# Four runs of tiles instead of three, the inputs' stores issued by ScalarE, and the first pair's loads moved to the memory stage

## The chip, the cores and the metric

One core of one Trainium2 chip. The metric is the device time of one launch in microseconds; lower is better.

## What is computed

One inference step of a one-layer encoder, all in float32. 1024 prompt rows and 32 sample rows of width 1024 go through it. Cut to what matters:

```python
h = rmsnorm(x)
z = h @ w_in                       # 2720 columns: c_q 384, c_kv 256, k_r 32, d_q, d_k, d_v, m_q 512 each
q = rmsnorm(c_q) @ w_uq            # 8 heads of 96, the last 32 columns rotated
k, v = c_kv @ w_uk, c_kv @ w_uv    # c_kv normed, k_r rotated
o_a = mla_attend(q, k, k_r, v)             # chunk-causal, chunks of 64
o_b = rmsnorm(diff_attend(d_q, d_k, d_v))  # two softmax maps per head with ALiBi
o_m = mem_attend(m_q, mem_k, mem_v)        # 256 memory rows
merged = sum(sigmoid(h @ w_gate_j + b_j) * (o_j @ w_br_j) for j in "abm")
x = x + merged @ w_o
t = rmsnorm(x)
scores = (t @ peer_wq) . subkeys           # 8 heads, 2 x 128 keys
idx, g = top16 of the 16 x 16 sums of the two top16 lists, softmax of the best
x = x + sum_k g_k * gelu(peer_u[idx_k] . t) * peer_v[idx_k]   # 8 heads x 16 rows a token
y = rmsnorm(x)
```

The sample rows also attend to 128 cached rows. Outputs are y and the new rows of the caches.

## The kernel before

The rows are cut into nine tiles: 0 to 7 of 128 prompt rows each, and the sample (tile 8, 32 rows). `RUNS` groups them into spans that go through the dense stages together: (0, 1, sample), (2, 3, 4), (5, 6, 7). A span needs the keys of all earlier tiles, so the attend stage of span 2 reads up to eight key blocks of 128.

Each span passes the stages inputs, memory (span 0 alone), attend, merge, out and score. **inputs** (`inputs_sp`, `inputs_pe`, `inputs_act`, `inputs_dve`) norms and turns x, streams w_in through two buffers in ten chunks (`load_w_in`, each load waits for the products of the chunk two before), and puts latents, keys, queries and values away in DRAM scratch; the queue of SP issues all loads and all these stores in one order. **memory** does the memory rows' keys and values and the cached ones (`memory_loads`, `memory_sp`). **attend** runs jobs (pair of heads g, kind mla, diff or mem, head u, tile t), 60 per span of three tiles: scores, maximum, exp, turn, weighting with values. Keys, queries and values of a pair are loaded again for each g into single buffers (`load_mla`, `load_keys`, `load_values`), when the pair before is done with them; in span 0 even the first pair's loads start only once the stage is open. **merge** has 24 units (`D_UNITS`) of 8 + 4 matmuls with the span's rows as moving columns, with w_gate and w_br streamed through three buffers. **out** multiplies with w_o and norms, **score** makes the expert scores, with peer_wq streamed through two buffers. Every span loads all weights again. `open_stage` lets SP open a stage once PE, ScalarE and VectorE have left the one before and SP's own waits at its end are over.

Beside this runs the **expert stream**. For each of 66 groups (tile, head), 16 slots: GpSimd gathers 128 rows of peer_u and, V_LAG = 48 slots later, 128 rows of peer_v (`gather`, L659, 512 KB each); VectorE takes the dot product (L1894) and ranks the next group in four pieces (`rank`), ScalarE does gelu and spreads weights, PE adds four slots' rows into y_sum (`weigh_rows`, L2060). One slot is one step, 1108 of them after a prelude of 6. A group can only start when its tile has been scored.

GpSimd's gathers are in an order of their own. PE, ScalarE and VectorE weave steps and dense ticks into one order each (`weave`), and `plan` says how many steps stand ahead of each dense tick:

```python
first = PRELUDE + TOPK * FIRST[sp.place] - 24
goal = 2 * HEADS + 10 if sp.i == 0 else first + GOAL        # GOAL = 24 + 4 * TOPK
turn = min(first, done + int((goal - done) * dense / (dense + scoring))) if sp.i else 0
```

`FIRST[place]` is the first group of the span's first tile. So a span's steps up to its score stage end at `first`, and some 88 more are placed beside its 16 score ticks; span 0 has none before its score stage and 26 in it. Within a part the steps are spread by the costs in `ticks`.

Names in the profile: A_ belongs to inputs, B_ to memory, C_ to attend, D_ to merge, E_ to out, F_ to score, G_ to the experts. L808 are the inputs' products, L796 and L1323 transposes, L1305 attend's scores, L1560 and L1564 merge's matmuls, L1646 those of out, L1749 and L1760 those of score. L589 is `open_stage`.

## Time and profile before

| | |
|---|---|
| median of 3 runs | 4283.67 us (4277.94 to 4287.48) |
| profiled execution | 4299.65 us, its span 4297.9 us |
| PE busy | 2824.4 us, 66% |
| DVE busy | 2352.2 us, 55% |
| ACT busy | 841.8 us, 20% |
| POOL busy | 2380.8 us, 55% |
| gathers on the software queue | 1107.43 MB, 68.9% of the 16 DMA engines' span |
| loads and stores on SP's queue | 244.23 MB, 17.2% |
| those on ScalarE's queue | 22.56 MB, 1.7% |

Busy time is time in which an engine works on instructions; matmuls overlap their weight loads (PEld). The clock is the share of TensorE's full 2.4 GHz that was granted. The DMA share is the mean busy share of the core's 16 DMA engines. Times in a trace count from the span's start. No engine is busy throughout, so the page as a whole doesn't name a bound; it has to be read by stage.

### The profile page before, as it was taken

The page shows a single profiled execution, that of the slowest core. Times are in us where ns is not written, and L with a number is a line of the kernel's source. Part 1 is how long each engine was busy: PE and PEld are TensorE (multiplying, and loading weights), DVE is VectorE, ACT ScalarE, POOL GpSimd, SP SyncE. Part 2 cuts the span into 40 slices and gives each one's busy share as a digit, 9 for nine tenths or more (in the row PEclk, how much of TensorE's full clock was granted, in tenths as well). Part 3 has the DMA queues.
Part 4 walks back from the last instruction along what each step waited for, and adds up shares of the span by engine and source line. Part 5 has one row for each costly group of instructions (what it writes and reads, how often), then busy time and mean ns, then how long its engine had stood idle before and what let it go on. Part 6 is the DMA issues. An engine that isn't in the chain of part 4 may idle for free.

```text
span 4297.9 us, 38861 instructions
## 1 busy us (share of the span) xinstructions
PE 2824.4 (66%) x12071; PEld 1493.4 (35%) x12071; DVE 2352.2 (55%) x6012; ACT 841.8 (20%) x1881; POOL 2380.8 (55%) x2148
## 2 busy tenths in 40 slices
PE   7979987867779965568677778987454332333234
PEld 4657754544445422234444444533121000000000
DVE  1132146567765555646378776654566656656650
ACT  1253002234421110112133342111011001000000
POOL 1000023557756456756367676653777777777774
PEclk9968998977779987789767788988686555555555
DMA  6334376989999999989899999997999999999997
GB/s 219 107 95 142 124 251 227 345 330 372 371 350 394 351 354 337 384 302 390 298 334 345 333 372 379 380 346 291 344 380 377 365 370 355 371 369 368 361 367 262
DMA packets 542876, 1376.70 MB, mean 320 GB/s; under 512 B 50672, under 2 KB 248880, under 8 KB 542672
## 3 DMA queue, kind: packets, MB, share of 16 engines
q0 software_dynamic: 304128, 1107.43, 68.9%
q1 hardware_dynamic: 223328, 244.23, 17.2%
q10 hardware_dynamic: 15216, 22.56, 1.7%
q8 instruction: 99, 1.62, 0.2%
q14 instruction: 105, 0.86, 0.1%
HBM read 1320.44 MB, written 53.59 MB: 320 GB/s over the span
## 4 chain that ended last, share of the span: by engine, by line
PE 31%; POOL 24%; issue 14%; DMA 12%; DVE 10%; ACT 3%; DVEq 3%; another core or an unknown queue 2%; SPq 1%; ACTq 0%; POOLq 0%
POOL G_v_rows L659 13%; POOL G_u_rows L659 11%; PE scores L1560 6%; PE scores L808 6%; DMA G_v_rows<-in_peer_v,G_idxT 5%; PE y_sum L2060 4%; DVE G_u_rows L1894 3%; PE scores L1564 3%; PE scores L1646 3%; PE scores L1749 2%; PE scores L1305 2%; DMA A_w_in<-in_w_in 1%; DMA scratch_dkT<-A_dkT 1%; PE o L1340 1%
## 5 line engine op out<-in xcount | busy, mean ns | idle before, releaser
L659 POOL DMA_INDIRECT G_v_rows<-in_peer_v,G_idxT x1056 | 1194.6, 1131 | 781.8 <-PE y_sum L2060 425.2
L659 POOL DMA_INDIRECT G_u_rows<-in_peer_u,G_idx x1056 | 1171.6, 1109 | 753.6 <-issue 312.7
L1894 DVE CUSTOM_DVE_ANT_0 G_u_rows<-G_u_rows,G_h 128x1024 f32<-128x1024 f32 x1056 | 1274.1, 1221 | 522.3 <-DMA G_u_rows<-in_peer_u,G_idx 478.6
L2060 PE MATMUL y_sum<-G_v_rows,G_zw 128*32 128x512 f32 x4224 | 770.4, 867 | 951.2 <-DMA G_v_rows<-in_peer_v,G_idxT 943.7
L2060 PEld LDWEIGHTS y_sum<-G_v_rows,G_zw 128*32 128x32 f32 x4224 | 152.5, 139 | 1447.3 <-issue 1444.1
L808 PE MATMUL scores<-A_w_in,A_hT 128*128 128x256 f32 (+2 forms) x864 | 226.9, 423 | 43.3 <-DMA A_w_in<-in_w_in 35.9
L1560 PE MATMUL scores<-D_hT,D_w_gate 128*128 128x384 f32 (+1 forms) x768 | 237.8, 463 | 0.0
L808 PEld LDWEIGHTS scores<-A_w_in,A_hT 128*128 128x128 f32 x864 | 171.7, 202 | 97.0 <-DMA A_w_in<-in_w_in 37.1
L621 POOL MEMSET G_zw<- 128x1024 f32 x2 | 1.9, 963 | 359.9 <-SPq L589 359.9
L1323 PE MATMUL turn<-ident,C_probs 128*128 128x128 f32 x635 | 139.7, 338 | 90.6 <-ACT C_pT L1404 56.5
L1560 PEld LDWEIGHTS scores<-D_hT,D_w_gate 128*128 128x128 f32 x768 | 144.2, 190 | 96.3 <-issue 21.2
L1794 DVE COPY F_sc<-scores 128x256 f32<-128x256 f32 (+1 forms) x72 | 29.4, 422 | 233.7 <-PE scores L1760 173.7
L1323 PEld LDWEIGHTS turn<-ident,C_probs 128*128 128x128 f32 x635 | 89.1, 175 | 185.0 <-issue 89.7
L2017 ACT ACTIVATE G_gelus<-G_dots 128x16 f32<-128x16 f32 x66 | 14.2, 216 | 669.6 <-DVEq L1898 497.1
L1391 ACT ACTIVATE C_probs<-C_probs,C_ntop 128x128 f32<-128x128 f32 (+5 forms) x144 | 104.8, 729 | 185.3 <-DVEq L1465 131.3
L808 PE MATMUL scores<-A_hT,A_w_in 128*128 128x384 f32 x384 | 135.3, 508 | 8.1 <-issue 8.1
L1593 DVE TENSOR_TENSOR D_part<-D_gate,scores 128x384 f32<-128x384 f32 (+1 forms) x48 | 25.0, 521 | 209.4 <-ACT D_gate L1579 126.4
L1749 PE MATMUL scores<-h2T,F_w_q 128*128 128x384 f32 (+1 forms) x384 | 127.5, 492 | 17.8 <-DMA F_skT<-scratch_skT 17.8
L1404 ACT ACTIVATE C_pT<-turn 128x512 f32<-128x512 f32 (+3 forms) x216 | 102.6, 475 | 164.4 <-PE turn L1323 96.4
L1305 PE MATMUL scores<-C_k_diff,C_q_diff 32*128 32x512 f32 (+4 forms) x416 | 109.1, 634 | 39.0 <-DVE C_ntop L1462 26.9
L1305 PE MATMUL scores<-C_k_mla,C_q_mla 104*128 104x512 f32 (+4 forms) x208 | 101.3, 608 | 45.1 <-SPq L589 32.6
L1749 PE MATMUL scores<-h2T,DF_w 128*128 128x384 f32 (+1 forms) x384 | 125.2, 485 | 2.3 <-issue 2.0
(278 smaller groups left out, 3894.9 us busy)
## 6 DMA issues: line engine op xcount, KB each, us to landing
A_w_in<-in_w_in SPq DMA_DIRECT2D x24, 1024.0 KB
D_w_gate<-in_w_gate SPq DMA_DIRECT2D x24, 1024.0 KB
G_u_rows<-in_peer_u,G_idx POOLq DMA_INDIRECT x1056
G_v_rows<-in_peer_v,G_idxT POOLq DMA_INDIRECT x1056
DF_w<-in_w_gate SPq DMA_DIRECT2D x12, 1024.0 KB
DF_w<-in_peer_wq SPq DMA_DIRECT2D x12, 1024.0 KB
F_w_q<-in_peer_wq SPq DMA_DIRECT2D x12, 1024.0 KB
G_sc<-scratch_sc ACTq DMA_DIRECT2D x66, 128.0 KB
```

What stands on the lines that cost most here:

```text
L659: pool.indirect_dma_start(out=buf[:, :], out_offset=None, in_=table, in_offset=bass.IndirectOffsetOnAxis(ap=rows, axis=0)).then_inc(signal ...
L808: last = pe.matmul(self.ps_m[n % 4][:, 0:width], lhs[c], rhs[c], start=(c == 0), stop=(c == len(lhs) - 1))
L1305: last = pe.matmul(self.ps_s[(slot + k) % 2][:, c:c + n], lhs, rhs, start=True, stop=True)
L1323: last = pe.transpose(ps_t[at % banks][0:w, b - c:b - c + P], probs[:, b:b + w], ident[:, :])
L1391: act.activation(probs[:, 0:keys], src[:, 0:keys], ACT.Exp, bias=m["ntop"][:, col:col + 1], scale=-1.0 if kind == "diff" else 1.0, accum_o ...
L1404: last = act.activation(m["pT"][j % 2][:, c:c + full], src[:, 0:full], ACT.Copy)
L1560: pe.matmul(gates[:, 0:n], m["w_gate"][b][:, c, block], m["hT"][:, c, :], start=(c == 0), stop=(c == DC - 1))
L1564: last = pe.matmul(branch[:, 0:n], m["w_br"][b][:, c, block], m["oT"][:, 4 * b + c, :], start=(c == 0), stop=(c == 3))
L1646: last = pe.matmul(self.ps_s[t % 2][0:r, 512 * half:512 * half + 512], mergedT[:, c, t * P:t * P + r], m["w_o"][c][:, 512 * half:512 * hal ...
L1749: last = pe.matmul(self.ps_m[k % 2][:, 0:n], w[:, c, j * P:(j + 1) * P], m["h2T"][:, c, :], start=(c == 0), stop=(c == DC - 1))
L1894: dve.tensor_tensor_reduce(out=self.u_rows[slot][:, :], in0=self.u_rows[slot][:, :], in1=self.h2[t % 2][:, :], scale=1.0, scalar=0.0, op0= ...
L2060: last = pe.matmul(self.ps_y[32 * c:32 * (c + 1), cols], self.zw[b % 2][:, lo:lo + 32], self.v_rows[(4 * quad + c) % SLOTS_G][:, cols], st ...
```

## The change

`RUNS` becomes (0), (1, 2), (3, 4, sample), (5, 6, 7). With it, code that took two tiles in a span for granted (norms of x, roots) now asks for the number.

The stores of the inputs stage (vm, kT, qT, dqT, mqT, dk, dv, dkT) leave SP's order and are issued by ScalarE, each right behind the copy that fills its buffer. SP keeps the loads, the hT store, ckv and krope, and the masks.

The first pair's mla and diff loads of span 0 are issued when the memory stage opens, before its stores (`first_heads`); the buffers of span 0's attend stage are placed above the inputs' weights for that. The wait for the memory stage's stores moves from its end to behind the opening of attend. Loads of cached keys and values are functions of their own (`load_cached_keys`, `load_cached_values`, `first_cached`), which matter for a first span with the sample in it; here `cached` is 0.

```diff
-RUNS = ((0, 1, SAMPLE), (2, 3, 4), (5, 6, 7))
+RUNS = ((0,), (1, 2), (3, 4, SAMPLE), (5, 6, 7))
...
+            above_weights = self.top + DC * SPANS[0].width + Q_LORA // P * HEADS * QK + 2 * KV_LORA // P * BR
+            with ExitStack() as inner:
+                self.pad(inner, "C_over_weights", above_weights, sb)
+                self.C.append(self.attend_memory(inner, SPANS[0], sb))
...
+                above_attend = 0
+                if sp.i:
+                    with ExitStack() as ctx:
+                        self.pad(ctx, f"C_over_hT{sp.i}", above_hT, sb)
+                        self.C.append(self.attend_memory(ctx, sp, sb))
+                        above_attend = self.top
...
         for name, u in o.units:
-            own = sp.own(u // 2 if name in ("dk", "dv") else u % nt)
+            own = sp.own(u % nt)
             if (name, u) == ("dv", 0):
                 self.masks_stored(eng) if i == 0 else self.first_keys(eng, sp)
             if name == "lat":
                 eng.wait_ge(self.a_lat, self.nt0[i] + u + 1)
                 eng.dma_start(s["ckv"][own, :], m["kv"][u][:, 0:KV_LORA]).then_inc(self.a_kv_out, 16)
                 eng.dma_start(s["krope"][own, :], m["krr"][:, u, :]).then_inc(self.a_kv_out, 16)
-            elif name == "ups":
-                taken(("v", u))
-                eng.dma_start(s["vm"][own, :], m["v_sb"][:, :]).then_inc(self.a_v_out, 16)
-            elif name == "heads":
-                turned(("kT", 2 * u + 1))
-                eng.dma_start(s["kT"].rearrange("c p n -> p c n")[0:QK, :, own], m["kT"][0:QK, :, :]).then_inc(self.a_k_out, 16)
-                turned(("qT", 2 * u + 1))
-                eng.dma_start(s["qT"].rearrange("c p n -> p c n")[0:QK, :, sp.lo + u * P:sp.lo + (u + 1) * P], m["qT"][0:QK, :, :]).then_inc(self.a_q_out, 16)
-            elif name in ("dq", "mq"):
-                taken((name, u))
-                k = (4 if name == "mq" else 0) + u
-                eng.dma_start(s[name + "T"][u, :, sp.cols], m["flat"][k % 2][:, 0:sp.width]).then_inc(self.a_flat_out[k % 2], 16)
-                if u % 2:
-                    self.load_w_in(eng, sp, 4 + 2 * (name == "mq") + u // 2)
-            elif name in ("dk", "dv"):
-                t, half = divmod(u, 2)
-                taken((name, u))
-                if half:
-                    eng.dma_start(s[name][own, :], m["row"][t][:, :]).then_inc(self.a_row_out, 16)
-                if name == "dk" and t == nt - 1:
-                    self.load_w_in(eng, sp, 8 + half)
-            else:
-                turned(("dkT", u))
-                eng.dma_start(s["dkT"].rearrange("c p n -> p c n")[:, :, own], m["dkT"][:, :, :]).then_inc(self.a_dkT_out, 16)
+            elif name in ("dq", "mq") and u % 2:
+                self.load_w_in(eng, sp, 4 + 2 * (name == "mq") + u // 2)
+            elif name == "dk" and u // 2 == nt - 1:
+                self.load_w_in(eng, sp, 8 + u % 2)
...
+        def copied(key):
+            act.wait_ge(self.a_turn_out, self.a_turn0[i] + o.turn[key] + 1)
+
+        def taken(key):
+            act.wait_ge(self.a_act, self.a_act0[i] + o.taken[o.mm[key]])
...
+                taken(("v", u))
+                act.dma_start(s["vm"][own, :], m["v_sb"][:, :]).then_inc(self.a_v_out, 16)
...
+                copied(("kT", 2 * u + 1))
+                act.dma_start(s["kT"].rearrange("c p n -> p c n")[0:QK, :, own], m["kT"][0:QK, :, :]).then_inc(self.a_k_out, 16)
+                copied(("qT", 2 * u + 1))
+                act.dma_start(s["qT"].rearrange("c p n -> p c n")[0:QK, :, sp.lo + u * P:sp.lo + (u + 1) * P],
+                              m["qT"][0:QK, :, :]).then_inc(self.a_q_out, 16)
...
+                taken((name, u))
+                act.dma_start(s[name + "T"][u, :, sp.cols], m["flat"][k % 2][:, 0:sp.width]).then_inc(self.a_flat_out[k % 2], 16)
...
+                if half:
+                    taken((name, u))
+                    act.dma_start(s[name][own, :], m["row"][t][:, :]).then_inc(self.a_row_out, 16)
...
+                copied(("dkT", u))
+                act.dma_start(s["dkT"].rearrange("c p n -> p c n")[:, :, own], m["dkT"][:, :, :]).then_inc(self.a_dkT_out, 16)
...
+        self.first_heads(eng, sp)
...
-        eng.wait_ge(self.b_stored, 16 * 8)
...
+    def load_cached_keys(self, eng, sp, buf, top, src, c, signal):
+        eng.dma_start(buf[0:top, sp.keys:sp.keys + PAST], src[c, :, CACHE:CACHE + PAST]).then_inc(signal, 16)
...
+    def load_mla_values(self, eng, sp, g, cached=True):
+        m, s = self.C[sp.i], self.s
+        self.load_values(eng, sp, m["v_mla"], s["vm"], g, self.c_vmla)
+        if sp.sample and cached:
+            self.load_cached_values(eng, sp, m["v_mla"], s["vm"][CACHE:CACHE + PAST, :], g, self.c_vmla)
+
+    def load_diff(self, eng, sp, g, cached=True):
+        m, a, s = self.C[sp.i], self.a, self.s
+        eng.dma_start(m["q_diff"][:, :], s["dqT"][g, :, sp.cols]).then_inc(self.c_diff, 16)
+        self.load_keys(eng, sp, m["k_diff"], P, s["dkT"], g, self.c_diff, cached)
+        self.load_values(eng, sp, m["v_diff"], s["dv"], g, self.c_diff)
+        if sp.sample:
+            self.load_cached_values(eng, sp, m["v_diff"], a["cache_diff_v"], g, self.c_diff)
+
+    def first_heads(self, eng, sp):
+
+        for u in range(2):
+            self.load_mla(eng, sp, 0, u, False)
+        self.load_mla_values(eng, sp, 0, False)
+        self.load_diff(eng, sp, 0, False)
+
+    def first_cached(self, eng, sp):
+        m, s = self.C[sp.i], self.s
+        for u in range(2):
+            self.load_cached_keys(eng, sp, m["k_mla"][u], MASKED, s["kT"], u, self.c_cached)
+        self.load_cached_values(eng, sp, m["v_mla"], s["vm"][CACHE:CACHE + PAST, :], 0, self.c_cached)
+        self.load_cached_keys(eng, sp, m["k_diff"], P, s["dkT"], 0, self.c_cached)
...
-                if g or i == 0:
+                if g:
                     self.load_mla(eng, sp, g, u)
             if g:
                 eng.wait_ge(self.c_weighed, done + o.last["mla"] + 1)
-            if g or i == 0:
-                self.load_values(eng, sp, m["v_mla"], s["vm"], s["vm"][CACHE:CACHE + PAST, :], g, self.c_vmla)
             if g:
+                self.load_mla_values(eng, sp, g)
                 eng.wait_ge(self.c_weighed, done + o.last["diff"] + 1)
-            eng.dma_start(m["q_diff"][:, :], s["dqT"][g, :, sp.cols]).then_inc(self.c_diff, 16)
-            self.load_keys(eng, sp, m["k_diff"], P, s["dkT"], g, self.c_diff)
-            self.load_values(eng, sp, m["v_diff"], s["dv"], a["cache_diff_v"], g, self.c_diff)
+            if g or i:
+                self.load_diff(eng, sp, g)
+            else:
+                eng.wait_ge(self.b_stored, 16 * 8)
+                if sp.sample:
+                    self.first_cached(eng, sp)
```

## Rows read from the trace of the kernel before

**Rows 1.** By stage: length, busy PE, PEld, DVE, ACT, POOL (instructions), clock, DMA, GB/s.

```profile
0.00:183.00 183.00, 154.53 (x583) 107.11 (x583) 26.27 (x84) 35.06 (x69) 12.72 (x34) 0.95 0.58 184
...
235.00:368.00 133.00, 111.08 (x491) 83.22 (x491) 58.39 (x257) 81.80 (x316) 0.00 (x0) 0.64 0.28 80
368.00:516.00 148.00, 144.97 (x603) 113.53 (x603) 20.99 (x47) 17.94 (x38) 1.85 (x2) 0.99 0.42 136
516.00:564.00 48.00, 44.40 (x120) 18.09 (x120) 11.67 (x15) 4.38 (x10) 0.00 (x0) 0.99 0.44 161
564.00:671.00 107.00, 85.29 (x352) 62.97 (x352) 58.14 (x166) 11.77 (x27) 32.96 (x27) 0.88 0.82 284
671.00:885.00 214.00, 165.98 (x671) 108.08 (x671) 110.97 (x309) 44.54 (x89) 97.64 (x85) 0.90 0.87 307
885.00:1247.00 362.00, 264.62 (x1332) 144.13 (x1332) 284.86 (x762) 150.17 (x377) 244.43 (x217) 0.73 0.96 355
1247.00:1466.00 219.00, 214.94 (x813) 112.67 (x814) 118.51 (x290) 36.41 (x56) 134.50 (x120) 0.99 1.03 380
1466.00:1554.00 88.00, 69.25 (x232) 31.22 (x234) 52.64 (x125) 13.06 (x25) 40.63 (x39) 0.90 0.85 323
1554.00:1860.00 306.00, 165.84 (x682) 75.69 (x675) 169.07 (x415) 29.95 (x56) 203.66 (x176) 0.74 0.98 358
1860.00:2113.00 253.00, 185.70 (x799) 113.37 (x797) 114.82 (x324) 45.60 (x91) 123.06 (x115) 0.86 0.92 340
2113.00:2643.00 530.00, 396.21 (x2067) 221.52 (x2068) 403.92 (x966) 202.71 (x427) 356.16 (x314) 0.76 0.94 344
2643.00:2876.00 233.00, 220.03 (x819) 113.96 (x818) 129.84 (x313) 41.46 (x63) 140.84 (x127) 0.96 1.01 371
2876.00:2970.00 94.00, 64.62 (x219) 28.17 (x218) 54.12 (x129) 12.97 (x24) 41.00 (x38) 0.84 0.82 308
2970.00:3257.00 287.00, 164.49 (x688) 75.16 (x687) 156.81 (x395) 27.21 (x51) 196.89 (x168) 0.79 0.95 350
3257.00:4298.00 1041.00, 332.23 (x1488) 63.26 (x1488) 572.55 (x1408) 77.47 (x148) 754.43 (x690) 0.56 0.96 356
```

**Rows 2.** Waits of PE, 2970 to 3257: total us, times, longest.

```profile
PE y_sum L2060 <- DMA G_v_rows<-in_peer_v,G_idxT: 105.0, 14, 18.4
```

**Rows 3.** Waits in span 2's attend, 2113 to 2643, of PE, DVE and POOL.

```profile
PE y_sum L2060 <- DMA G_v_rows<-in_peer_v,G_idxT: 16.3, 7, 4.8
...
DVE G_u_rows L1894 <- DMA G_u_rows<-in_peer_u,G_idx: 12.4, 8, 3.9
...
POOL G_v_rows L659 <- PE y_sum L2060: 78.6, 15, 17.0
```

**Rows 4.** L2060 (y_sum) alone by stretch: length, PE busy, PEld busy, clock, DMA.

```profile
885.00:1247.00 362.00, 76.25 (x432) 14.55 (x432) 0.73 0.96 355
1247.00:1466.00 219.00, 30.78 (x256) 7.00 (x256) 0.99 1.03 380
...
2113.00:2643.00 530.00, 114.97 (x640) 21.61 (x640) 0.76 0.94 344
```

**Rows 5.** The chain that ended last, 60 to 120 us: start, length, what.

```profile
70.61 14.44 DMA scratch_dqT<-A_flat
```

**Rows 6.** PE's timeline as span 0's attend begins: start, length, idle before.

```profile
238.64 0.76 PE L1305 MATMUL scores<-C_k_mla,C_q_mla 104*128 104x128 f32 x2 [12.47 <-DMA C_k_mla<-scratch_kT]
```

**Rows 7.** PE's timeline in the memory stage: start, length.

```profile
194.05 0.60 PE L1099 MATMUL turn<-ident,B_mn 128*128 128x128 f32 x4
194.49 0.60 PE L1099 MATMUL o<-ident,B_mn 128*128 128x128 f32 x4
```

**Rows 8.** SP's timeline in span 1's inputs: start, length of issue.

```profile
812.06 12.96 SPq L734 DMA_DIRECT2D scratch_qT<-A_qT  x1
```

**Rows 9.** Waits of PE in span 2's inputs, 1860 to 2113.

```profile
PE scores L808 <- DMA A_w_in<-in_w_in: 21.6, 2, 14.4
```

**Rows 10.** ScalarE's issues of one line: ns min/median/max, first and last start.

```profile
L1948 ACTq DMA_DIRECT2D G_sc<-scratch_sc x66: 325/327/357, 586.6 to 4077.6; - x66
```

More of the change, by code:

```diff
@@ L179, in __init__ @@
         self.k_in = 48 if sp.sample else 16
+        self.cached = 16 if sp.sample and sp.i == 0 else 0
         self.mems = 1 + sp.sample
@@ L274, in memory @@
                 first = sb(outer, f"DF_w{sp.i}", [P, DC, 2 * P]), sb(outer, f"DF_w_br{sp.i}", [P, 4, 2 * P])
-                with ExitStack() as ctx:
-                    self.pad(ctx, f"C_over_hT{sp.i}", above_hT, sb)
-                    self.C.append(self.attend_memory(ctx, sp, sb))
-                    above_attend = self.top
+                above_attend = 0
[4 more added lines that the diff above has]
+                        above_attend = self.top
                 with ExitStack() as ctx:
@@ L501, in counts @@
         self.c_turn0 = sums([o.turns for o in C_OF])
-        self.c_mla0 = sums([PAIRS * (16 + o.k_in) for o in C_OF])
-        self.c_vmla0 = sums([PAIRS * o.k_in for o in C_OF])
-        self.c_diff0 = sums([PAIRS * (16 + 2 * o.k_in) for o in C_OF])
+        self.c_mla0 = sums([PAIRS * (16 + o.k_in) - o.cached for o in C_OF])
+        self.c_vmla0 = sums([PAIRS * o.k_in - o.cached for o in C_OF])
+        self.c_diff0 = sums([PAIRS * (16 + 2 * o.k_in) - o.cached for o in C_OF])
         self.c_mem0 = sums([PAIRS * (16 + 32 * o.mems) for o in C_OF])
@@ L710, in inputs_sp @@
             self.memory_loads(eng)
-        def turned(key):
-            eng.wait_ge(self.a_turn_out, self.a_turn0[i] + o.turn[key] + 1)
-        def taken(key):
-            n = o.mm[key]
-            eng.wait_ge(self.a_act, self.a_act0[i] + o.taken[n])
         for name, u in o.units:
-            own = sp.own(u // 2 if name in ("dk", "dv") else u % nt)
+            own = sp.own(u % nt)
             if (name, u) == ("dv", 0):
@@ L899, in take @@
             act.activation(dst, src, ACT.Copy, scale=scale).then_inc(self.a_act, 1)
+        def copied(key):
+            act.wait_ge(self.a_turn_out, self.a_turn0[i] + o.turn[key] + 1)
+        def taken(key):
+            act.wait_ge(self.a_act, self.a_act0[i] + o.taken[o.mm[key]])
         if i == 0:
-            self.take_root(act, sp, 0)
-            self.take_root(act, sp, 1)
+            for t in range(min(2, nt)):
+                self.take_root(act, sp, t)
         for t in range(nt):
@@ L911, in inputs_act @@
         for name, u in o.units:
+            own = sp.own(u // 2 if name in ("dk", "dv") else u % nt)
             if name == "lat":
@@ L1002, in inputs_dve @@
             self.before_norms(dve, sp)
-            self.norm_x(dve, sp, 0)
-            self.norm_x(dve, sp, 1)
+            for t in range(min(2, nt)):
+                self.norm_x(dve, sp, t)
         for t in range(nt):
@@ L1208, in banks, with load_keys, load_values @@
         return [self.ps_t[:, :], self.ps_y[:, 0:512]], [self.ps_o[:, :], self.ps_y[:, 512:D]]
-    def load_keys(self, eng, sp, buf, top, src, c, signal):
-        parts = [(0, 0, sp.keys)] + [(sp.keys, CACHE, PAST), (sp.keys + PAST, SEQ, DEC)] * sp.sample
-        for lo, src_lo, n in parts:
-            eng.dma_start(buf[0:top, lo:lo + n], src[c, :, src_lo:src_lo + n]).then_inc(signal, 16)
-    def load_values(self, eng, sp, buf, rows, cache, g, signal):
+    def load_keys(self, eng, sp, buf, top, src, c, signal, cached=True):
+        eng.dma_start(buf[0:top, 0:sp.keys], src[c, :, 0:sp.keys]).then_inc(signal, 16)
+        if sp.sample:
+            eng.dma_start(buf[0:top, sp.keys + PAST:sp.keys + SAMPLE_KEYS], src[c, :, SEQ:TOK]).then_inc(signal, 16)
+            if cached:
+                self.load_cached_keys(eng, sp, buf, top, src, c, signal)
+    def load_cached_keys(self, eng, sp, buf, top, src, c, signal):
+        eng.dma_start(buf[0:top, sp.keys:sp.keys + PAST], src[c, :, CACHE:CACHE + PAST]).then_inc(signal, 16)
+    def load_values(self, eng, sp, buf, rows, g, signal):
         cols = slice(g * P, (g + 1) * P)
@@ L1285, in scores @@
                 if kind == "mla":
-                    pe.wait_ge(self.c_mla[u], self.c_mla0[i] + (g + 1) * (16 + o.k_in))
+                    pe.wait_ge(self.c_mla[u], self.c_mla0[i] + (g + 1) * (16 + o.k_in) - o.cached)
                 elif kind == "diff":
-                    pe.wait_ge(self.c_diff, self.c_diff0[i] + (g + 1) * (16 + 2 * o.k_in))
+                    pe.wait_ge(self.c_diff, self.c_diff0[i] + (g + 1) * (16 + 2 * o.k_in) - o.cached)
                 else:
                     pe.wait_ge(self.c_mem, self.c_mem0[i] + (g + 1) * (16 + 32 * o.mems))
+            if t == SAMPLE and o.cached and g == 0:
+                pe.wait_ge(self.c_cached, 64)
             q = slice(sp.tiles.index(t) * P, (sp.tiles.index(t) + 1) * P)
```

15 lines of the change are left out of this document (9 added, 6 removed).

## The prediction

> **What bounds the kernel now.** Read the table by stage first [rows 1]. Two streams are woven into every engine's order: the dense stream (inputs, memory, attend, merge, out, score for each span of tiles), and the expert stream of 1108 steps, each with one gather of peer_u, one of peer_v 48 steps later, a dot product on VectorE and a quarter of a y_sum matmul group on PE. The plan fixes how many steps stand ahead of each dense tick, so the time splits into three parts: until span 1 opens (671 us, 26 steps), spans 1 and 2 with their steps (1189 and 1397 us), and the tail of 372 steps after the last score (1041 us, 2.80 us a step).
>
> Second, ask of each stage who waits for whom. In the tail and in a score stage the steps set the pace: in 2970 to 3257, PE waited 105 us for gathered rows [rows 2] while 87 steps went by, 3.3 us each. In the attend stage it is the other way round. The DMA share reads 0.94 there [rows 1], but PE waited only 16 us and DVE only 12 us of 530 for gathered rows, while POOL stood 79 us because PE had not yet used the rows that lay ready [rows 3]. So attend is bound by the chain PE, DVE, ACT, in which the steps are passengers. A merge is plain PE: 214.9 of 219 us busy, clock 0.99 [rows 1].
>
> **How much a step costs in a dense-bound stage.** Attend without steps (span 0) took 133 us for 111 us of PE work, a factor of 1.2. Take the y_sum part [rows 4] from the PE time of spans 1 and 2: 264.6 - 76.3 = 188.3 and 396.2 - 115.0 = 281.2 us of dense work, for 111 and 158 steps. With 1.2 x dense + b x steps, 362 and 530 us both give b = 1.22 us. 0.94 x dense + 1.68 x steps fits these two spans as well (364 and 530), and its price of a step is near DVE's busy time in the tail, 572.6 us for the 321 dots left there, 1.78 each [rows 1]. Either way a step taken out of attend gives back 1.2 to 1.7 us, not the 2.8 us that it costs where gathers set the pace. In a merge it gives back 30.8 us / 64 steps = 0.48 us [rows 4].
>
> **The change, part by part.** It is a new cut of tiles, ScalarE issuing the inputs' stores (26 per span of three tiles: eight flat rows and six per tile), and the first pair's loads moved beside the memory stage. The plan formula (same goals, new FIRST) gives these steps for inputs, attend, merge, out, score. Before: 52, 111, 64, 16, 88 (span 1) and 55, 158, 67, 17, 87 (span 2). After: 19, 34, 24, 7, 88 (tiles 1, 2), then 40, 79, 36, 13, 87 (3, 4, sample), then 37, 107, 45, 12, 87 (5, 6, 7). The total beside dense work stays 715 and the tail stays 372, so the tail is again 1041 us. But three score stages of 87 steps now take 262 steps instead of 175, and the dense work of one more round of weights is added.
>
> *Until span 1 opens*, now for tile 0 alone:
> - inputs: by the shapes 22 MB of weights and memory data must come in; at the 284 GB/s of stretch 564 to 671 that is 77 us, plus some 16 us before the first product and 4 us for the last stores: 97 (was 183). That the memory loads hold up what is queued behind them shows in the chain: a store took 14.4 us at 70.6 [rows 5]; on ACT's queue this store no longer stands behind them, but the w_in chunks still do. Bounds 85 and 115.
> - memory 52, as now (183 to 235).
> - attend: 20 jobs instead of 60 at 133/60 = 2.2 us is 44, and with one tile per head the loads of the next pair are no longer covered by the other tiles' jobs: some 4 us for each of 4 pairs, 60. The preload takes off most of the 12.5 us that PE waited for the first keys [rows 6]: 50 (was 133). SP's wait for the memory stage's stores moves behind the opening; only the first q_mem, k_mem and v_mem loads are queued behind it, and they are wanted four jobs later. Bounds 40 and 65.
> - merge: PE does four 128-column transposes in 0.44 us [rows 7], so 0.11 us an instruction and 24 x 24 x 0.11 = 63 us; the weights are 18.9 MB and 1.5 MB of w_o, 72 us at 284 GB/s, and 8 us for the first: 80 (was 148). This stage turns from PE-bound to load-bound.
> - out: one projection of 14 us and the norm chain, 24 (was 48). Score with the first 26 steps: 79 (was 107), since 20 gathers at 1.5 us and the chain to the first rank stay. Bounds 65 and 95.
> Sum 382 us, against 671: 289 us earlier. Bounds 345 and 425.
>
> *Inputs of the three spans.* Without steps 183 - 16 = 167 us; 214 and 253 us with 52 and 55 steps make 1.2 us a step. For 384 columns: 167 + 40 x 1.2 = 215 and 167 + 37 x 1.2 = 211; two tiles 114 + 23 = 137. The stores: SP stood 13 us over one qT store [rows 8] and PE waited 21.6 us for w_in in the second inputs stage [rows 9]. With the stores gone from SP's order these loads leave earlier. ACT pays 0.33 us per issue, a length that 66 loads hold even in the tail [rows 10], so 26 issues are 9 us spread over a stage in which ACT is 45 of 253 us busy; queued behind them are evacuations that PE waits for, and the tail's gelu. I take 7 to 10 us off per stage: 130 + 205 + 205 = 540. Bounds: no relief, 563; every w_in wait gone and PE at its busy time, 470.
> The Trainium skill (DMA: Bandwidth & Descriptors, "Issuing engines are not separate DMA queues") says that transfers from any issuing engine run on the same 16 DMA engines and that spreading them only saves issue time, usually small. By that rule the relief is nothing but SP's issue time; no run here shows it yet, and with none at all the sum would be 23 us more.
>
> *Attend.* Dense PE work per job grows with key blocks: 188.3/60 = 3.1 us at 4 blocks on average, 281.2/60 = 4.7 at 7. That makes 94 us for tiles 1, 2 and 176 for 3, 4, sample. With (1.2, 1.22): 154 + 308 + 468 = 930. With (0.94, 1.68): 145 + 298 + 444 = 887. I take the middle, 908.
> *Merge.* 188 us of PE at 384 columns is 125 at 256; span 0 measured 140 at 288. With 0.5 us a step: 137 + 158 + 211 = 506.
> *Out.* 48 us for 2.25 tiles without steps, 88 and 94 with 16 and 17: about 1.9 us a step. 56 + 73 + 83 = 212.
> *Score.* Step-bound, so narrower matmuls give nothing: 300 + 300 + 287 = 887 (306 and 287 now).
> Sum 3053 us where 1189 + 1397 = 2586 stood: 467 more.
>
> Total 382 + 3053 + 1041 = 4476, with 1.75 us outside the span 4478, against the profiled 4299.65: 178 us or 4.1% more. The median of the runs is 0.4% under the profiled time, so 4461 us. The earlier start (289 us) is real, but it buys time only if the steps are the scarce thing. Of the 540 steps that rode beside inputs, attend, merge and out, 87 move into a third score stage: they give back some 1.2 us each and cost 3.3 there, and the third round of dense work comes on top.
>
> **Rivals.**
> *The steps are the scarce thing everywhere* (faster). For it: DMA share 0.92 to 0.98 in nearly all of 885 to 3257. Against it: [rows 3]. Then spans 1 to 3 take 715 steps at (1189 + 1397)/715 = 3.62 us, 2588, and one more round of weights, by the shapes 47 MB, at the 350 GB/s of the last score stage 134 us: 382 + 2722 + 1041 = 4145, 4131 in the median's scale. It decides if attend of the last span falls below some 370 us.
> *Dense stages run at PE's pace once gathers and stores get out of their way* (slower, but less). Inputs 470 and attend at 1.2 x dense + 0.72 x steps (y_sum alone), 661 + 158 = 819: 159 us less than forecast, 4303. Against it: DVE, 76% busy in attend, pays 1.7 us a step. With part of it, 4303 to 4390.
> *Span 0 does not shrink.* If loads for one tile are latency-bound everywhere, span 1 opens at 425, and stores on ACT hold up evacuations by 9 us a stage: 4461 + 43 + 27 = 4530.
> *The preload does nothing*, as the first scores wait for something else: 10 us, inside the range.
>
> **How the numbers follow.** Forecast, 4390 to 4550: 0.66. Dense at PE's pace, 4303 to 4390: 0.18. Steps scarce, 4130 to 4275: 0.11. Over 4550: 0.05. The range is 4325 to 4550. Measurement can tell about 0.2% (9 us) from no change: faster 0.12, within 0.02, slower 0.86.
>
> **What would show it.** Span 1's w_uq load near 382 us (345 to 425). Merge of span 0 near 80 us with DMA share over 0.8. The last span's attend at 440 to 470 us with 107 steps, DMA share under 0.9 and POOL waiting for PE; at 370 us the first rival has won. Three score stages of 285 to 300 us each. Last score's end near 3435, tail 1041. Inputs near 205 us, with w_in waits under 10 us. The prediction is wrong if a step costs more than 2.5 us in attend, or if score stages with 256 or 288 columns fall below 250 us.

## The result, and the profile after

| | before | after |
|---|---|---|
| median of 8 runs | 4288.95 us (4277.94 to 4303.74) | 4475.21 us (4464.31 to 4493.41) |
| ratio | | 1.0432, 95% interval 1.0410 to 1.0454 |
| profiled span | 4297.9 us | 4485.8 us |
| span 1 opens | 671.4 us | 399.6 us |
| inputs, attend, merge and out of all later spans, steps in them | 1993 us, 540 | 2160 us, 453 |
| the later score stages, steps in them | 589 us, 175 | 874 us, 262 |
| tail, 373 steps (1114 less 26 and 715; the 372 given so far is one short) | 1044.5 us | 1052.5 us |

The change makes the kernel 4.3% slower. The last four lines add up to the difference of the spans: 272 us won by the early start, 167 lost in the dense stages, 285 in a third score stage, 8 in the tail: 188. (Stage lengths here and below run from SP's opening of one stage to the next; the tail begins with the last score matmul.)

The table by stage, kernel after. Columns as in [rows 1]. Span 0's attend, merge and score; span 1's attend; then all of span 3 and the tail:

```profile
148.00:205.00 57.00, 34.20 (x136) 25.84 (x136) 21.47 (x104) 34.72 (x120) 0.03 (x1) 0.51 0.37 109
205.00:278.00 73.00, 69.26 (x577) 68.69 (x577) 11.58 (x40) 10.10 (x25) 1.82 (x2) 0.94 0.80 260
...
304.00:400.00 96.00, 47.49 (x284) 44.58 (x283) 51.88 (x151) 9.37 (x26) 30.45 (x28) 0.71 0.86 301
...
527.00:695.00 168.00, 123.37 (x520) 73.44 (x518) 107.27 (x332) 76.41 (x228) 66.40 (x65) 0.64 0.72 243
...
2229.00:2433.00 204.00, 175.63 (x736) 111.11 (x737) 82.49 (x242) 41.70 (x83) 81.20 (x79) 0.92 0.89 318
2433.00:2860.00 427.00, 333.55 (x1844) 198.47 (x1843) 316.88 (x737) 192.11 (x406) 236.67 (x215) 0.80 0.87 307
2860.00:3074.00 214.00, 211.57 (x768) 114.08 (x768) 99.89 (x246) 33.64 (x51) 95.64 (x90) 0.99 0.89 309
3074.00:3145.00 71.00, 59.91 (x185) 26.54 (x186) 34.21 (x79) 10.71 (x20) 29.90 (x27) 0.90 0.85 316
3145.00:3435.00 290.00, 158.12 (x657) 74.10 (x655) 158.46 (x397) 28.71 (x53) 184.54 (x160) 0.76 0.91 331
3435.00:4486.00 1051.00, 329.80 (x1504) 63.52 (x1504) 575.68 (x1412) 77.47 (x148) 771.04 (x693) 0.59 0.96 354
```

The last span holds the same three tiles in both kernels. Its attend fell from 530 to 427 us with 107 steps instead of 158, and the DMA share from 0.94 to 0.87. Its score stage and the tail look as in [rows 1].

Waits in that attend, first group, and in the last score stage, second group (engine, what it waited with, for whom: total us, times, longest):

```profile
POOL G_v_rows L667 <- PE y_sum L2101: 126.4, 19, 10.8
...
PE turn L1364 <- ACT C_pT L1445: 28.8, 19, 5.0
```

```profile
PE y_sum L2101 <- DMA G_v_rows<-in_peer_v,G_idxT: 97.5, 9, 17.5
```

In attend POOL stood 126 us behind PE where it stood 79 [rows 3], and PE has no wait for gathered rows at all. In the score stage PE stood 97.5 us for them, as in [rows 2]. The two kinds of stage are limited by different things, as before, and the change moved 87 steps from the first kind to the second.

PE's first score matmul of span 0's attend, and the w_in wait of span 3's inputs:

```profile
147.25 0.71 PE L1346 MATMUL scores<-C_k_mla,C_q_mla 104*128 104x128 f32 x4 [3.64 <-SPq L597]
```

```profile
PE scores L789 <- DMA A_w_in<-in_w_in: 5.9, 1, 5.9
```

The preload took the wait for the first keys from 12.47 us [rows 6] to 3.64, and what is left is for SP's opening. The wait for w_in is 5.9 us instead of 21.6 [rows 9]; the first experiments tell how much of that is the cut and how much the stores.

### The profile page after: what moved, and what is told of

Its sections match the earlier page's. It is cut to its first block, busy times and chain, and to the rows that moved or that the text cites. A ratio compares the mean times of both kernels' runs of the same rounds, so it can differ in the third digit from the quotient of the medians.

```text
span 4485.8 us, 41230 instructions
## 1 busy us (share of the span) xinstructions
PE 2844.7 (63%) x13031; PEld 1613.5 (36%) x13031; DVE 2360.8 (53%) x6078; ACT 869.1 (19%) x1954; POOL 2363.8 (53%) x2148
## 4 chain that ended last, share of the span: by engine, by line
PE 32%; POOL 24%; issue 13%; DMA 11%; DVE 8%; ACT 4%; another core or an unknown queue 3%; DVEq 2%; SPq 2%; ACTq 1%; PEldq 0%; POOLq 0%; PEld 0%
POOL G_v_rows L667 13%; POOL G_u_rows L667 12%; PE scores L1601 7%; PE scores L789 7%; PE y_sum L2101 4%; PE scores L1605 4%; DMA G_v_rows<-in_peer_v,G_idxT 2%; DVE G_u_rows L1935 2%; PE scores L1346 2%; PE o L1381 2%; PE scores L1687 2%; DMA A_w_in<-in_w_in 1%; PE scores L1790 1%; PE turn L1364 1%
## 5 line engine op out<-in xcount | busy, mean ns | idle before, releaser
L667 POOL DMA_INDIRECT G_v_rows<-in_peer_v,G_idxT x1056 | 1181.0, 1118 | 1131.4 <-PE y_sum L2101 772.5
L1601 PE MATMUL scores<-D_hT,D_w_gate 128*128 128x128 f32 (+3 forms) x1024 | 242.3, 390 | 7.2 <-DMA D_w_br<-in_w_br_b 7.2
L1601 PEld LDWEIGHTS scores<-D_hT,D_w_gate 128*128 128x128 f32 x1024 | 175.2, 191 | 73.6 <-issue 14.2
L789 PEld LDWEIGHTS scores<-A_w_in,A_hT 128*128 128x128 f32 x864 | 169.5, 199 | 78.4 <-DMA A_w_in<-in_w_in 18.1
L789 PE MATMUL scores<-A_hT,A_w_in 128*128 128x384 f32 (+2 forms) x512 | 140.8, 434 | 34.9 <-issue 17.9
L1790 PE MATMUL scores<-h2T,F_w_q 128*128 128x128 f32 (+3 forms) x512 | 137.7, 433 | 33.8 <-DMA F_skT<-scratch_skT 33.8
L1790 PE MATMUL scores<-h2T,DF_w 128*128 128x128 f32 (+3 forms) x512 | 130.2, 417 | 20.8 <-DMA DF_w_br<-scratch_skT 19.2
L1634 DVE TENSOR_TENSOR D_part<-D_gate,scores 128x128 f32<-128x128 f32 (+3 forms) x64 | 27.5, 429 | 211.5 <-ACT D_gate L1620 178.7
L1432 ACT ACTIVATE C_probs<-C_probs,C_ntop 128x512 f32<-128x512 f32 (+6 forms) x144 | 104.9, 729 | 173.0 <-DVEq L1506 128.6
L1601 PE MATMUL scores<-D_hT,DF_w 128*128 128x128 f32 (+3 forms) x512 | 129.2, 409 | 14.0 <-DMA D_hT<-scratch_hT 10.3
L1508 DVE TENSOR_REDUCE C_ntop<-scores 128x1 f32<-128x256 f32 (+7 forms) x108 | 65.6, 608 | 130.8 <-PE scores L1346 111.7
```

What stands on the lines that cost most here:

```text
L667: pool.indirect_dma_start(out=buf[:, :], out_offset=None, in_=table, in_offset=bass.IndirectOffsetOnAxis(ap=rows, axis=0)).then_inc(signal ...
L789: last = pe.matmul(self.ps_m[n % 4][:, 0:width], lhs[c], rhs[c], start=(c == 0), stop=(c == len(lhs) - 1))
L1432: act.activation(probs[:, 0:keys], src[:, 0:keys], ACT.Exp, bias=m["ntop"][:, col:col + 1], scale=-1.0 if kind == "diff" else 1.0, accum_o ...
L1601: pe.matmul(gates[:, 0:n], m["w_gate"][b][:, c, block], m["hT"][:, c, :], start=(c == 0), stop=(c == DC - 1))
L1790: last = pe.matmul(self.ps_m[k % 2][:, 0:n], w[:, c, j * P:(j + 1) * P], m["h2T"][:, c, :], start=(c == 0), stop=(c == DC - 1))
```

## The experiments

The edits are to the kernel after, unless the text says otherwise. Ratios are to the kernel before, run on the same chip.

### The parts one by one

`cut_alone` is the kernel before with the new `RUNS` and what the one tile needs; SP issues the stores, and the first pair loads in attend. `old_cut` is the kernel after with the old runs.

```diff
 cut_alone (kernel before)
-RUNS = ((0, 1, SAMPLE), (2, 3, 4), (5, 6, 7))
+RUNS = ((0,), (1, 2), (3, 4, SAMPLE), (5, 6, 7))
 old_cut (kernel after)
-RUNS = ((0,), (1, 2), (3, 4, SAMPLE), (5, 6, 7))
+RUNS = ((0, 1, SAMPLE), (2, 3, 4), (5, 6, 7))
```

> The kernel before with the new cut of tiles only; SP still issues the inputs' stores, and the first pair's loads of span 0 start when attend opens. My theory: the cut makes the whole loss, and the two other parts give back about 30 us (three inputs stages shorter by 7 to 10 us each and some 10 us at the first attend). So 4510 us, ratio 1.05 against the kernel before, inputs stages at 135, 215, 211 us. Rival (stores on ScalarE make the loss by holding up its evacuations): below 4440 us.

> The changed kernel with the old three spans (0, 1, sample), (2, 3, 4), (5, 6, 7): ScalarE issues the stores and the first pair is loaded beside the memory stage. My theory: a small gain, 4289 less 10 us at the first attend, less 10 to 20 us in span 0's inputs and 7 to 10 us in each of the two others, about 4250 us (ratio 0.99). Rival (ScalarE's issues hold up evacuations under full queues): at or above 4289 us, inputs of spans 1 and 2 at 219 and 254 us or longer.

Measured: cut_alone 4506.87 us, ratio 1.0468 (1.0432 to 1.0505); old_cut 4301.75 us, ratio 0.9980 (0.9959 to 1.0001). The cut alone makes the whole loss. The other two parts together are worth about 0.2% in the old cut (4250 us was expected, so this missed) and some 0.3% in the new one, both at the edge of what can be measured.

The inputs stages of the three later spans took 126.8, 210.2 and 203.0 us in cut_alone and 127.0, 209.5 and 203.2 us in the kernel after: no relief from stores on ScalarE. The Trainium skill (DMA: Bandwidth & Descriptors, "Issuing engines are not separate DMA queues") says that issuing from several engines saves only the time of issuing, usually small; in the new cut these stages agree. PE's w_in wait in the last inputs stage of cut_alone (2254 to 2458), then of old_cut (1863 to 2100):

```profile
PE scores L808 <- DMA A_w_in<-in_w_in: 4.7, 1, 4.7
```

```profile
PE scores L789 <- DMA A_w_in<-in_w_in: 6.9, 1, 6.9
```

So each of the two alone takes the wait of 21.6 us down: the cut (37 steps beside this stage instead of 55) to 4.7, and the stores with the old cut and the old 55 steps to 6.9. In the old cut the wait in span 1's inputs fell as well, from 14.4 to 8.8, and the two stages got shorter by 6 and 17 us (213.3 and 237.1 against 219.3 and 254.1). So there the stages are relieved, which fits the 13 us that one store had held SP [rows 8], but the median of the whole shows no more than 0.2%; span 1's attend took 373.6 us in old_cut and 357.1 before. Done to the new cut, which has little w_in wait left, the same move gives nothing. The preload: in the new cut memory took 47.5 against 53.2 us and attend 57.4 against 58.3, 6.6 us less; in the old cut memory 47.0 against 52.9 but attend 143.1 against 138.8.

### What a step costs beside dense work

`no_ride` places no step beside inputs, attend, merge and out; all wait for the score stages. The same work is done.

```diff
-            turn = min(first, done + int((goal - done) * dense / (dense + scoring))) if sp.i else 0
+            turn = done
```

> The changed kernel with no expert step placed beside inputs, attend, merge and out of spans 1 to 3; they all stand in the score stages (172, 255 and 288 steps). It measures the dense stages alone. Theory (steps are passengers of a chain that is bound by dense work): the last span's attend takes 337 us if the pair (1.2 x dense, 1.22 a step) holds and 264 us if (0.94, 1.68) holds; inputs of the last span 167 us, merges 125, 140, 188 us; the whole 5200 to 5400 us, since 452 steps then cost 2.8 to 3.3 us each with nothing beside them. Rival (the gathers' transfers bound these stages): attend falls below 200 us and the whole stays within 100 us of 4475 us.

Measured: 5289.69 us, one run. The table by stage, kernel no_ride, last span: inputs, attend, merge, then score with 288 steps:

```profile
2647.00:2812.00 165.00, 147.93 (x576) 103.20 (x577) 18.21 (x68) 30.91 (x62) 5.27 (x6) 0.96 0.50 162
2812.00:3128.00 316.00, 287.81 (x1427) 207.64 (x1428) 134.28 (x264) 167.30 (x359) 0.00 (x0) 0.75 0.16 48
3128.00:3318.00 190.00, 188.07 (x579) 110.24 (x577) 21.93 (x40) 15.70 (x26) 0.00 (x0) 0.99 0.31 100
3371.00:4197.00 826.00, 327.58 (x1438) 108.80 (x1437) 490.55 (x1236) 75.07 (x142) 607.16 (x542) 0.67 0.97 362
```

Alone, attend runs at PE's pace: 288 of 316 us busy, DMA share 0.16. All dense stages of the three spans take 1715 us without steps and 2160 with 453: 445 / 453 = 0.98 us a step. In the score stages 172, 255 and 288 steps took 492, 763 and 826 us, 2.9 us a step. Against the kernel after, the score stages gained 1208 us for these 453 steps (2.67 each), the dense stages lost 445 and the tail gained 38: 801 of the 802 us between the two spans. A step moved out of the dense stages costs 1.7 us on balance, the tail left out; why the tail grew with the same steps in it is open.

The last attend stages of the kernels that end with the tiles 5, 6, 7 give the price's form. Length by number of steps: 0 steps 317 us, 107 steps 427, 158 steps 530, and in kernels further down 124 steps 457 and 180 steps 563, 567 and 571. Runs with the same steps differ here by up to 9 us (cut_alone took 419 with 107). Up to 107 steps one costs 1.03 us, from 107 to 158 about 2.0, from 158 to 180 1.5 to 1.9. The price is not constant; the steps beyond some 107 cost about twice as much as those below. Over all four dense stages of these tiles it is the same: 724 us with no step, 916 with 201 (0.95 each), 1111 with 297, so that the last 96 cost 2.0 each.

### Which part of a step it is

`half_gather` moves 2 KB for each index instead of 4 KB. It reads the table as half rows, so they are not the halves of the rows that were meant, and the other half of the buffers is zero; its sums are thus other ones, but every gather is there with half its bytes. `half_dot` gathers all, but leaves half of each dot product out.

```diff
 half_gather
-        pool.indirect_dma_start(out=buf[:, :], out_offset=None, in_=table,
+        pool.indirect_dma_start(out=buf[:, 0:D // 2], out_offset=None, in_=table.rearrange("e (h d) -> (e h) d", h=2),
 half_dot
-  out=self.u_rows[slot][:, :], in0=self.u_rows[slot][:, :], in1=self.h2[t % 2][:, :],
+  out=self.u_rows[slot][:, 0:D // 2], in0=self.u_rows[slot][:, 0:D // 2], in1=self.h2[t % 2][:, 0:D // 2],
```

> The changed kernel with gathers of 512 instead of 1024 columns (256 KB each; the other half of each buffer is zero, so half of the experts' dot products and sums is left out). Everything else stays. Theory (inputs, attend, merge, out are bound by the dense chain, score stages and tail by the gather stream): the last span's attend stays at 427 us within 15 us, merges within 5 us. In score stages and tail a step falls from 2.9 us to 2.5 us if GpSimd's own 0.94 us + 0.3 us a gather takes over from the transfers, so the tail is 930 us. Rival (shared transfers slow the dense stages down): attend of the last span falls by over 40 us.

> The changed kernel with each dot product over 512 instead of 1024 columns (half of the sum is left out; gathers stay whole), which takes some 0.56 us of VectorE's 1.7 us a step. Theory (a step's price beside attend is VectorE's time in the shared order): attend of the last span falls from 427 us by 107 x 0.56 = 60 us at most, 30 us at least; merges, score stages and tail stay within 10 us. Rival (the price is PE's y_sum): attend stays within 10 us.

Measured: half_gather 4349.77 us, half_dot 4391.32 us, one run each. Both expectations missed in part: the tail of half_gather was to be 930 us, and attend of half_dot shorter by 30 to 60. Last attend and tail of half_gather, then of half_dot:

```profile
2365.00:2787.00 422.00, 332.33 (x1846) 198.65 (x1848) 306.61 (x722) 186.52 (x391) 235.42 (x212) 0.83 0.62 184
...
3305.00:4348.00 1043.00, 334.32 (x1509) 64.03 (x1508) 576.64 (x1415) 77.45 (x148) 805.23 (x696) 0.58 0.64 182
```

```profile
2415.00:2829.00 414.00, 332.75 (x1855) 201.85 (x1854) 254.91 (x726) 189.01 (x395) 215.45 (x214) 0.84 0.90 317
...
3357.00:4388.00 1031.00, 329.38 (x1515) 63.92 (x1513) 403.60 (x1415) 77.45 (x148) 675.99 (x695) 0.60 0.97 361
```

*Attend.* Halving the bytes took 5 us off 427, and halving the dots 13 us, though DVE's busy time fell by 62. Both lie near the 9 us by which equal stages differ, and far below the 110 us that the steps cost. Neither the transfers nor DVE binds there. What is left is PE's own work for the step (73.9 us of y_sum in this stage, 0.71 a step) and the order of the chain; which of the two was not separated.

*Inputs and merge.* Here the bytes do count: the three inputs stages took 506 us with half of them instead of 540, a third of the 103 us that 96 steps cost there, and the three merges 522 instead of 539.

*Tail.* The surprise is here: with half the bytes (182 GB/s, share 0.64) the tail is 1042 us, as long as with all of them (354 GB/s, share 0.96). The transfers, with their share of 0.96 in [rows 1], are thus not all that holds this pace. GpSimd's gather instructions of peer_v in the tail, kernel after, half_gather and half_dot (ns min/median/max):

```profile
L667 POOL DMA_INDIRECT G_v_rows<-in_peer_v,G_idxT x371: 934/986/1984, 3434.3 to 4464.1; - x186
```

```profile
L670 POOL DMA_INDIRECT G_v_rows<-in_peer_v,G_idxT x372: 942/1340/1996, 3306.5 to 4328.6; - x186
```

```profile
L667 POOL DMA_INDIRECT G_v_rows<-in_peer_v,G_idxT x372: 932/937/1454, 3356.1 to 4368.2; - x186
```

A gather instruction takes at least 0.93 us and is followed by some 0.3 us before the next; over half of the starts in the tail lie 1.2 to 1.3 us apart in all three kernels, whatever the bytes. In half_gather the mean instruction of 1.16 us and the 0.3 us behind it fill 1.46 of the 1.47 us from start to start: GpSimd's queue sets the pace. In the kernel after they fill 1.42 of 1.49 us. In half_dot the instructions themselves shrink (771 to 676 us in sum), and with the 0.3 us they fill only 1.28 of 1.46; but then the DMA share is 0.97 at 361 GB/s and the tail is only 21 us shorter. The time of GpSimd's instruction and the transfer time lie close together, and taking away either alone leaves the other. That the transfers are what is left in half_dot is argued from the share; both at once were not tried.

*Score stages.* They fell to 274.8, 275.4 and 262.2 us with half the bytes, 15 to 26 us each, against 290.2, 295.4 and 288.1, and to 282.2, 284.5 and 271.1 with half the dots, 8 to 17 each. There too both are a small part.

### How many steps a score stage should hold

If a step costs 1 us beside dense work at low density and 3 in a score stage, `GOAL` is worth more than the cut. `goal56` places 56 steps beside a score stage instead of 88.

```diff
-GOAL = 24 + 4 * TOPK
+GOAL = 24 + 2 * TOPK
```

> The changed kernel with GOAL = 56 instead of 88: 32 steps fewer in each score stage; they go beside the next span's dense stages, the last 32 into the tail. Theory (a step costs 3.3 us in a score stage, 1.2 to 2 us beside attend and inputs, 2.8 us in the tail): three score stages shorter by 100 us each, two spans longer by 40 to 60 us, the tail longer by 90 us: 4475 - 300 + 100 + 90 = 4365 us. Rival (a step costs about the same everywhere, as the gathers set the pace): 4475 us within 20 us.

Measured: 4410.03 us, ratio 1.0229 (1.0197 to 1.0262), 1.9% under the kernel after by the two ratios; 4365 us was expected. Against the profile of the kernel after, the three score stages lost 282 us, for 96 steps; span 2's dense stages gained 96 us for 32 steps more, span 3's 54 for 32, the tail 76 for 32. The steps taken out of the score stages cost 2.9 us there and 2.3 on average where they went. Beside span 2's dense stages they cost 3.0, so nothing was won on those; the gain is that of the other 64.

The same with 40 steps in the old cut, and in a cut that puts the sample into the last span, so that three full tiles come first and fewer groups are left for the tail:

```diff
 old_cut_goal40
+RUNS = ((0, 1, SAMPLE), (2, 3, 4), (5, 6, 7))
+GOAL = 24 + TOPK
 last_light_goal40
+RUNS = ((0, 1, 2), (3, 4, 5), (6, 7, SAMPLE))
+GOAL = 24 + TOPK
```

> The old three spans with ScalarE's stores and the early first pair, and GOAL = 40 instead of 88: 40 and 45 steps in the two later score stages instead of 88 and 87. By the prices of the runs so far (2.9 us a step in a score stage, 1.1 to 1.6 us beside dense work, 2.4 us in the tail): score stages -270 us, last span's other stages +95 us, tail +115 us, so about 4240 us, ratio 0.985. If the price beside dense work rises to 3 us (the last span's attend then holds 180 steps and is near the gathers' own pace): 4300 us.

> Spans (0, 1, 2), (3, 4, 5), (6, 7, sample) and GOAL = 40, else as the changed kernel. The opposite of the change: more tiles before the gathers start, fewer groups left after the last score (324 steps instead of 421). Theory (only steps beside dense work are cheap, so what counts is how many find room there): span 1 opens at 760 us, spans 1 and 2 take 2400 to 2500 us with 764 steps, tail 907 us: 4070 to 4170 us. Rival (an early start of the gathers is what counts): 4350 us or more, as the start is 90 us later than before and 360 us later than in the changed kernel.

Measured: old_cut_goal40 4210.82 us, ratio 0.9828 (0.9779 to 0.9877), faster than both kernels; last_light_goal40 4249.87 us, ratio 0.9917 (0.9885 to 0.9948). The first came close to its expectation of 0.985. The second missed both of its own, 4070 to 4170 us and 4350 or more. Against old_cut_goal40 its tail of 324 steps is 282 us shorter (893 us), but span 1 opens 73 us later (740 against 667) and the dense stages take 239 us more, with 671 steps beside them instead of 582. That many steps beside dense work are not cheap.

The new cut with 40 was not run, so how much of its 4.3% a better `GOAL` would give back beyond the 1.9% of goal56 is open.

### Whose gain it is, and where it ends

`before_goal40` changes that one number in the kernel before; `old_cut_goal40_b` repeats the run beside it, and `old_cut_goal24` goes one notch further.

```diff
 before_goal40 (kernel before)
-GOAL = 24 + 4 * TOPK
+GOAL = 24 + TOPK
 old_cut_goal24 (kernel after, old runs)
+GOAL = 24
```

> The kernel before with one number changed: 40 in place of 88 steps placed beside a score stage (spans 1, 2: inputs, attend, merge, out, score 52, 111, 64, 16, 40 and 63, 180, 76, 20, 45; tail 421 instead of 372). Theory that the whole gain of the old cut with 40 (4211 us) comes from that number: score stages 306 and 283 fall to 160 to 175, attend of the last span 530 to 560-570, inputs 254 to 265, merge 249 to 268, tail 1045 to 1175: about 4215 to 4240 us, ratio 0.984 to 0.990. Rival, that moving the stores and the first pair's loads is worth something once the steps lie thicker in inputs and attend: over 4245, ratio over 0.991.

> The old cut with 40 once more, beside the kernel before with 40 on the same chip. If the stores and the preload are worth what the old cut with 88 showed (0.2%), it is 0 to 15 us under that kernel; if 88 steps in the score stage hid their worth, 20 to 40 us.

> The kernel after with the cut of before and only 24 steps beyond the first as goal of a score stage (37 and 45 steps there, 6 fewer steps beside the attend of span 1, tail 437). If a step costs 3.0 us in a score stage, 2.8 in the tail and 1.2 to 2 beside attend, 16 steps moved from span 1's score stage and attend into the tail give nothing to speak of: within 10 us of the old cut with 40 (4211), so 4200 to 4221. Rival, that the score stages still have dense slack that a step fills at under 1 us: 4225 to 4240.

Measured on one chip: before_goal40 4221.32 us, ratio 0.9825 (0.9809 to 0.9842); old_cut_goal40_b 4218.34 us, 0.9822 (0.9800 to 0.9843); old_cut_goal24 4262.38 us, 0.9922 (0.9898 to 0.9946). The gain belongs to the number of steps; stores and preload add nothing that can be told apart from nothing. Setting the goal to 24 gives back 44 us, which neither expectation had.

The table by stage, kernel before_goal40: span 1's score, span 2's attend and score, the tail. Then span 1's score in old_cut_goal24:

```profile
1570.00:1729.00 159.00, 119.13 (x492) 63.70 (x484) 79.97 (x194) 16.68 (x33) 94.04 (x82) 0.90 1.01 375
1994.00:2561.00 567.00, 403.12 (x2149) 213.53 (x2149) 442.75 (x1069) 210.95 (x438) 413.56 (x353) 0.77 0.98 357
2912.00:3064.00 152.00, 127.57 (x523) 66.90 (x521) 83.48 (x215) 19.05 (x38) 102.09 (x94) 0.93 1.04 399
3064.00:4237.00 1173.00, 365.14 (x1683) 70.51 (x1681) 660.28 (x1624) 88.21 (x168) 858.32 (x778) 0.59 0.96 356
```

```profile
1531.00:1698.00 167.00, 119.24 (x485) 64.57 (x483) 75.21 (x185) 16.89 (x33) 82.74 (x78) 0.87 0.91 339
```

In before_goal40 the two score stages lost 277 us for 90 steps (3.1 each), span 2's other stages gained 72 us for 42 steps (1.7), the tail 129 for 48 (2.7). That is some 77 us, of which 16 went into small changes of spans 0 and 1: 61, the difference of the two profiled spans. PE's waits say the same, in span 1's score stage, of before_goal40 in 1570 to 1729 and of old_cut_goal24 in 1531 to 1698:

```profile
PE y_sum L2060 <- DMA G_v_rows<-in_peer_v,G_idxT: 12.3, 1, 12.3
```

```profile
PE scores L1790 <- DMA DF_w_br<-scratch_skT: 23.7, 1, 23.7
PE scores L1801 <- issue: 9.3, 4, 5.3
PE scores L1790 <- DMA F_skT<-scratch_skT: 8.2, 1, 8.2
```

At 88 steps PE stood 102.5 and 105.0 us a stage for gathered rows; at 40 it stands 12.3. From 88 down to 40 a step costs 3 us in a score stage. What it costs below 40 no run tells: old_cut_goal24 has 37 and 45 steps in its score stages where old_cut_goal40_b has 40 and 45. The stage with 37 was no shorter (166.9 against 162.7 us), and PE stood there for the score's own weights and not for gathered rows, which hints that the gain ends near 40, but it is three steps in one stage. What this run did change is 13 steps fewer beside span 1's dense stages, which gave 18 us (865.5 against 883.9), and 16 more in the tail, which cost 44.5. Span 2's dense stages took 20 us more with the same steps; no run explains that.

## Why the prediction was right

**The view that decided it** was that attend is bound by PE's chain and the score stages by the steps [rows 2, 3]. It held: no_ride's attend runs at PE's pace, score stages at 2.9 us a step. The dense stages grew by 167 us, and that is two things with opposite signs: more dense work, and 87 fewer steps beside it. The tiles 5, 6, 7 have both parts measured: 724 us of dense work, to which 297 steps added 387 us before (1.30 each) and 201 added 192 after. The kernel before was never run without its steps, so for its span 1 only an estimate can be had: at 0.95 to 1.30 us its 243 steps cost 231 to 316. All 540 then cost 618 to 703 us where the 453 of the kernel after cost 445, so the change saved 173 to 258 us there, and dense work alone grew by 340 to 425 (1715 against 1290 to 1375). The early start brings 272. So the dense work that now lies behind the start of the stream is more than the start brings, and the third score stage, 285 us, costs more than its steps save elsewhere.

**Term by term**, against the profiled span:

| | forecast | measured |
|---|---|---|
| span 1 opens | 382 | 399.6 |
| inputs | 540 | 539.7 |
| attend | 908 | 896.7 |
| merge | 506 | 539.1 |
| out | 212 | 184.4 |
| score | 887 | 873.7 |
| tail | 1041 | 1052.5 |

The sum is 10 us low, and the terms are off by up to 33 with both signs, so part of that closeness is luck; for merge and out it is not, see there.

**Where steps of it failed.**
- *Score stage of span 0*, 79 forecast, 96.1 measured: as much as the 18 us by which span 1 opens late, since the others, off by 2 to 7 us, cancel. That one tile would save 28 us was wrong. PE is busy 47 of 96 us; it waited 18.1 us for ScalarE's copies and 19.2 for score weights:

```profile
PE scores L1790 <- DMA DF_w_br<-scratch_skT: 19.2, 2, 11.2
```

  The loads of peer_wq are the same for one tile as for three, and with half the bytes of the gathers this stage came down to 87.9.
- *Merge of span 0* was to turn load-bound at 80 us. It took 73, with PE busy 69: still PE's stage, its 577 instructions at 0.12 us each, and its longest wait for w_br was 1.8 us. The 63 us that the prediction had for PE was the near one.
- *Inputs*: the sum is right and its reason is not. 23 us of relief from the stores were taken off; in this cut it is none, and cut_alone has 540.0 us without it (in the old cut the two stages gave 23 us). The dense part of two tiles was overestimated instead (114 against 104.4 in no_ride), and the price of a step was 1.04 to 1.19 rather than 1.2.
- *Attend*: both constant prices, 1.22 and 1.68, averaged a price of 1.03 and then 2.0; the dense part of the last span, 337 or 264 us in the two models, was 317. The first model gave 468 us for the last span, the second 444, measured 427.4. The nearness to DVE's 1.78 us a dot (all its work of the tail; the dot alone takes 1.22), which spoke for the second, means nothing: half of each dot took off 13 us.
- *Merge and out* are 33 us over and 28 under, and most of that is one error. [rows 1] puts the border between them at 1466 and 2876, but merge's last matmuls end at 1472.4 and 2881.6 and SP opened out at 1480.4 and 2893.1: by the openings the merges before took 232.6 and 249.4 us, not 219 and 233. Together 718 were forecast and 723.5 measured. The 0.5 us a step from [rows 4] is PE's busy time for it and not what the stage grows by: with tiles 5, 6, 7 a merge of 189.9 us grew by 0.54 a step with 45 and by 0.89 with 67, and that of two tiles by 1.03 with 24.
- *Preload*: span 1 opens at 399.6 against 408.6 us in cut_alone, forecast up to 10. 6.6 of these 9 us are in memory and attend, nearly all in memory (5.7), since the wait for its stores left that stage; 2.4 are in inputs.

**The rivals.** Steps scarce everywhere would have taken attend to 370 us; it took 427. Dense at PE's pace needed inputs of 470 and attends of 819; they took 540 and 897. ScalarE's stores held nothing up: the issues took 0.33 to 0.38 us, with one of 3.89:

```profile
L932 ACTq DMA_DIRECT2D scratch_dqT<-A_flat x16: 326/338/3892, 32.2 to 2326.9; - x16
```

What the prediction missed altogether is that the same reading [rows 2] showed where the kernel could gain: 100 us of waiting in each score stage, for steps of which most were cheaper elsewhere.

## What to carry to other kernels

When a background stream is woven beside stages of different kinds, price one unit of it in each kind of stage: run once with none of it beside dense work, and read how a stage grows with the count, for the price rises with the count (here from 1 us a step to 2 and, in one span, 3). Then move units from stages where the stream binds to stages where it rides, until the prices meet. A finer cut of the dense work repeats some of it and adds stages of the dear kind; here that was more than the earlier start brought. Draw the border of a stage at one and the same event in every profile that is compared. And don't take a DMA share of 0.96 as the only bound before a run with half the bytes has moved the time.

## What was not expected of the hardware

- The tail with 2 KB rows is as long as with 4 KB rows (1042.5 against 1052.5 us) at half the GB/s (182 against 354).
- GpSimd's gather of 128 rows takes 0.93 us at least and up to 2.0; it got shorter when VectorE's dot products were halved (mean 771 / 693 = 1.11 to 676 / 695 = 0.97 us) and not when the bytes were (805 / 696 = 1.16). In the kernel after's own tail, the 93 gathers that had a dot product beside them for over 0.8 of their first 0.93 us took 1.59 us on average, the 145 that had none 0.98. That VectorE's work lengthens GpSimd's instruction is what both show; through what, is open.
- One and the same issue can take very different times on SP. The 40 loads of w_in in the kernel after took 0.39 us to issue in the median and up to 13.99, the inputs' stores on ScalarE 0.33 to 0.38 us with one of 3.89. While such an issue lasts, SP issues nothing else; what stretches it, no run shows.
